# Sliding-window scores as 64-row matmul pairs with the ALiBi terms in the exponentials' bias, and a moved GLA output step

### What is the reference?

```python
s_band = einsum('bnikgd,bnjkd->bkgnij', qb, kband) * scale      # own and previous 128 keys
s_meta = einsum('bnikgd,bmkd->bkgnim', qb, km) * scale          # 16 meta keys
valid = (dist_band >= 0) & (dist_band < WINDOW) & (kj >= 0)
s_band = where(valid, s_band - slope * dist_band, NEG_INF)
s_meta = s_meta - slope * dist_meta
p = softmax(concat([s_meta, s_band, sink]))[..., :-1]
o_real = p[..., :16] @ vm + p[..., 16:] @ vband
...
o = concat([o_s, rms_norm(o_g) * silu(r_g)]);  h = LN(ALPHA * h + o @ w_out)
h = LN(ALPHA * h + (silu(h @ w_gate) * (h @ w_up)) @ w_down)
```

### What does the change do?

The queries and keys of the two key-value heads now lie in the two halves of the partitions, and a score matmul contracts 64 rows only. One step `sc` for each tile makes all four products (own and previous keys, two heads), in pairs on rows 0 to 63 and 64 to 127, into four banks. ALiBi and the sink leave the matmuls: ALiBi is a bias of the exponential for each partition, one value for each head, so each 512-column exponential becomes four of 128 columns. The exponentials of the second head are a step `se` of their own, half of a SwiGLU chunk later. The meta scores become step `mt`: four accumulating matmuls of 128 columns with block-shaped keys, one exponential of 128x128, and one 260-column matmul for each key-value head in `pv` in place of four of 65. The sink is added to the denominators on VectorE. In `tile_steps` the GLA output `o` comes right behind the first `pv`, and `m1`, `ot`, `og`, `mk` and the second `pv` stand elsewhere. Copies of projected queries and keys into SBUF go by 128 partitions in one instruction instead of two of 64.

```diff
+    c["ab"] = np.concatenate([slopes * (a[:, None] - 64.0), slopes * (a[:, None] - 192.0)], axis=1)
+    c["ind"] = np.repeat(np.eye(8), 16, axis=0)
+    dist = 128.0 * np.arange(32)[None, None, :] + 80.0 - np.arange(16)[None, :, None]
+    c["mb"] = (-slopes[:, None, None] * dist).reshape(128, 32)
     return c
...
@@ -83,14 +71,12 @@
 def tile_steps(b, j):
 
     half = ("half", 0, 0)
-    s = [("sc", b, 2 * j), half]
+    s = [("sc", b, j), half, ("se", b, j), ("mt", b, j), half, ("mk", b, 2 * j), ("kt", b, j), ("am", b, j), half]
+    s += [("ot", b, j - 1)] if j > 0 else []
     s += [("m1", b, j - 2)] if j > 1 else []
-    s += [half, ("mk", b, 2 * j), ("kt", b, j), ("am", b, j), half]
-    s += [("ot", b, j - 1)] if j > 0 else []
-    s += [half, ("pv", b, 2 * j), half]
+    s += [half, ("pv", b, 2 * j), ("o", b, j), half]
     s += [("op", b, j - 1), ("n1", b, j - 1)] if j > 0 else []
-    s += [("sc", b, 2 * j + 1), half, ("mk", b, 2 * j + 1), ("o", b, j), half]
-    s += [("og", b, j), half] + ([("pv", b, 2 * j + 1), half] if j < 3 else [half, ("pv", b, 2 * j + 1)])
+    s += [half, ("mk", b, 2 * j + 1), half, ("og", b, j), ("pv", b, 2 * j + 1), half, half]
     return s
...
@@ -111,9 +97,9 @@
 FIRST = """
         xl10 c000 ln00 t000 ln01 c001 t001 m000 m001 c002 xl11 ln02 c003 ln03 xl12 t002 t003 m002 m003 ml00 lo00 km00 gl00
         lg00 vs00 xl13 lg01 k00 sp00 cs00 cu00 kg00 vg00 qg00 cs01 cu01 qg01 vg01 kg01 ln10 m010 q00 ln11 q01 q02 ln12 rg00 kt00 am00
-        rg01 m011 ln13 mk00 q03 o00 am01 sc00 kt01 sc01 c010 pv00 c011 sc02 am02 mk01 mk02 o01 sc03 og00 kt02 pv01 t010 ot00
-        mk03 m012 og01 t011 pv02 c012 c013 am03 o02 m013 pv03 op00 n100 sc04 t012 ot01 sc05 mk04 pv04 t013 c100 m100 mk05 og02
-        op01 sc06 pv05 sc07 kt03 mk06 n101 o03 pv06 ot02 k10 mk07 og03 c101 m101 t100 op02 pv07 vs10 n102 ot03 q10 m102 op03
+        rg01 m011 ln13 mk00 q03 o00 am01 sc00 se00 mt00 kt01 c010 pv00 c011 mk01 pv01 sc01 se01 mt01 am02 mk02 o01 og00 kt02 t010 ot00
+        mk03 m012 og01 t011 pv02 c012 c013 am03 o02 m013 pv03 op00 n100 sc02 se02 mt02 t012 ot01 mk04 pv04 t013 c100 m100 mk05 og02
+        op01 sc03 se03 mt03 pv05 kt03 mk06 n101 o03 pv06 ot02 k10 mk07 og03 c101 m101 t100 op02 pv07 vs10 n102 ot03 q10 m102 op03
         t101 c102 n103 q11 m103 q12 vg10 c103 t102 t103 q13 gl10 gg00 gp00 gg01 lg10 lg11 gp01 sp10 cs10 cs11 cu10 kg10 vg11 cu11 qg10
         kg11 qg11 gg02 gp02 rg10 gg03 rg11 gp03
 """
...
@@ -230,9 +216,9 @@
     freed = [-4, -3, -2, -1]
     for n, step in enumerate(order):
         kind, b, i = step
-        k = NBANK.get(kind, 0) - (i % 2 if kind == "sc" else 0)
-        if b == 0 and kind in ("sc", "pv", "op"):
-            banks[step] = {"sc": [4, 5, 6][:3 - i % 2], "pv": [7], "op": [4 + 2 * (i % 2), 5 + 2 * (i % 2)]}[kind]
+        k = NBANK.get(kind, 0)
+        if b == 0 and kind in ("sc", "op"):
+            banks[step] = {"sc": [4, 5, 6, 7], "op": [4 + 2 * (i % 2), 5 + 2 * (i % 2)]}[kind]
             continue
         if kind in NBANK_META and b == 0 and (kind not in ("lg", "cu", "kg") or i == 1) and (kind != "rg" or i == 0):
             k += NBANK_META[kind]
...
@@ -312,15 +295,17 @@
         TOK = [sb(f"TOK{i}", [128, D], F32) for i in range(12)]
         HB = [sb(f"HB{i}", [128, D], BF16) for i in range(2)]
         HT0 = sb("HT0", [128, 8, TB], BF16)
-        HMT = sb("HMT", [128, 8, 16], BF16)
+        HMT = sb("HMT", [128, 8, 128], BF16)
         HT1 = sb("HT1", [128, 8, TB], BF16)
-        QST = sb("QST", [128, 8, TB], BF16)
-        KST = sb("KST", [128, 2, 640], BF16)
+        QST = sb("QST", [128, 4, TB], BF16)
+        KST = sb("KST", [128, 640], BF16)
         VS = sb("VS", [128, 5, 2, 65], BF16)
-        KMT = sb("KMT", [128, NT, 2, 16], BF16)
-        VM = sb("VM", [128, 2, 65], BF16)
+        KMZ = sb("KMZ", [128, 4, 144], BF16)
+        VMZ = sb("VMZ", [128, 8, 65], BF16)
+        VMT = sb("VMT", [128, 2, 64], F32)
         PT = [sb(f"PT{i}", [128, 2, TB], BF16) for i in range(2)]
-        PTM = sb("PTM", [128, 2, TB], BF16)
+        PTM = sb("PTM", [128, 2, 128], BF16)
+        DEN = sb("DEN", [128, 2, 4], F32)
         RDEN = sb("RDEN", [128, 2, 4], F32)
         AT = sb("AT", [128, NFC, TB], BF16)
         SGF = [sb(f"SGF{i}", [128, TB], F32) for i in range(2)]
...
@@ -799,41 +778,36 @@
                         mm_group(o[:, :], [(OT[i % 2][:, kk, :], W_OUT[:, kk, hf * 512:(hf + 1) * 512])
                                            for kk in range(8)]).then_inc(p_op, 1)
                 elif kind == "sc":
-                    n, j, k = 8 * b + i, i // 2, i % 2
-                    t = 4 * b + j
-                    qv = QST[:, 4 * k:4 * k + 4, j * 128:(j + 1) * 128]
-                    n0 = 2 * n - min(n, 2)
-                    on.wait_ge(m_aug, 48)
-                    on.wait_ge(a_q, 8 * b + 8)
-                    on.wait_ge(a_k, 2 * b + 2)
+                    t, nt = T, 1 if T == 0 else 2
+                    n0 = max(4 * t - 2, 0)
+                    on.wait_ge(a_q, 4 * b + 4)
+                    on.wait_ge(a_k, b + 1)
+                    for m in range(nt):
+                        for k in range(2):
+                            rows = slice(64 * k, 64 * k + 64)
+                            o = bank(bk[2 * m + k], a_pt, n0 + nt * k + m + 1)
+                            pe.matmul(o[:, :], lhsT=KST[rows, 128 * (i + 1 - m):128 * (i + 2 - m)], rhs=QST[rows, :, tc], start=True,
+                                      stop=True).then_inc(p_sc, 1)
+                elif kind == "mt":
+                    on.wait_ge(a_q, 4 * b + 4)
                     on.wait_ge(a_meta, A_META["km"])
-                    own = bank(bk[0], a_pt, n0 + 1)
-                    prev = bank(bk[1], a_pt, n0 + 2) if t > 0 else None
-                    pe.matmul(own[:, :], lhsT=KST[:, k, 128 + 128 * j:256 + 128 * j], rhs=qv, start=True, stop=True).then_inc(p_sc, 1)
-                    if t > 0:
-                        pe.matmul(prev[:, :], lhsT=KST[:, k, 128 * j:128 + 128 * j], rhs=qv, start=True, stop=True).then_inc(p_sc, 1)
-                    if k == 0:
-                        met = bank(bk[2], a_ptm, n + 2)
-                        for h in range(2):
-                            ins = pe.matmul(met[32 * h:32 * h + 32, :], lhsT=KMF[:, 32 * t + 16 * h:32 * t + 16 * h + 32],
-                                            rhs=QST[:, 4 * h:4 * h + 4, j * 128:(j + 1) * 128], start=True, stop=True)
-                        ins.then_inc(p_sc, 1)
+                    o = bank(bk[0], a_ptm, T + 1)
+                    mm_group(o[:, 0:128], [(KMF[:, 128 * g:128 * g + 128], QST[:, g, tc]) for g in range(4)]).then_inc(p_mt, 1)
                 elif kind == "pv":
                     n, j, k = 8 * b + i, i // 2, i % 2
                     t = 4 * b + j
-                    n0 = 2 * n - min(n, 2)
                     on.wait_ge(d_pt, n + 1)
-                    on.wait_ge(a_ptm, n + 1)
+                    on.wait_ge(a_ptm, t + 1)
                     on.wait_ge(d_vs, b + 1)
                     on.wait_ge(d_meta, D_META["vs"])
                     on.wait_ge(d_set, NDSET)
                     pb = bank(bk[0], d_ost, n + 1)
+                    pe.matmul(pb[:, 0:260], lhsT=PTM[:, t % 2, :], rhs=VMZ[:, 4 * k:4 * k + 4, :], start=True, stop=False)
                     for g in range(4):
                         o, gc = pb[:, g * 65:(g + 1) * 65], slice(g * 128, (g + 1) * 128)
-                        pe.matmul(o, lhsT=PT[k][:, 0, gc], rhs=VS[:, j + 1, k, :], start=True, stop=False)
                         if t > 0:
                             pe.matmul(o, lhsT=PT[k][:, 1, gc], rhs=VS[:, j, k, :], start=False, stop=False)
-                        ins = pe.matmul(o, lhsT=PTM[:, k, gc], rhs=VM[:, k, :], start=False, stop=True)
+                        ins = pe.matmul(o, lhsT=PT[k][:, 0, gc], rhs=VS[:, j + 1, k, :], start=False, stop=(g == 3))
                     ins.then_inc(p_pv, 1)
                 elif kind == "gg":
                     n = b * NFC + i
...
@@ -931,20 +907,18 @@
                 elif kind == "k":
                     on.wait_ge(p_k, b + 1)
                     if b > 0:
-                        on.wait_ge(a_k, 2 * b)
-                        on.wait_ge(p_sc, 20 * b - 2)
-                        act.activation(out=KST[0:64, :, 0:128], in_=KST[0:64, :, 512:640], func=AF.Copy).then_inc(a_kp, 1)
+                        on.wait_ge(a_k, b)
+                        on.wait_ge(p_sc, 16 * b - 2)
+                        act.activation(out=KST[:, 0:128], in_=KST[:, 512:640], func=AF.Copy).then_inc(a_kp, 1)
                         on.wait_ge(a_kp, b)
+                    act.activation(out=KST[:, 128:640], in_=PB[bk[0]][:, :], func=AF.Identity, bias=bias(C_K), scale=1.0).then_inc(a_k, 1)
+                elif kind == "km":
+                    on.wait_ge(p_meta, P_META["km"])
+                    on.wait_ge(g_set, 1)
                     for k in range(2):
```

(133 more changed lines are left out.)

67 lines of the change are left out of this document (20 added, 47 removed).

### Where does the old version spend its time?

One profiled execution on the slowest core, in us unless ns is written; L12 is line 12 of the kernel. 1 busy time (PEld: TensorE's weight loads), 2 busy tenths in 40 slices (PEclk: granted clock), 3 DMA queues, 4 the chain that ended last, 5 costly groups with the idle time before them and its releaser, 6 DMA issues.

```text
span 1511.5 us, 26951 instructions; the slowest of 8 cores (1504.2 to 1511.5 us)
## 1 busy us (share of the span) xinstructions
PE 1461.2 (97%) x9024; PEld 764.5 (51%) x9024; DVE 990.4 (66%) x1799; ACT 561.9 (37%) x1052; POOL 237.9 (16%) x244
## 2 busy tenths in 40 slices
PE   4979999989999999999999999999999999999997
PEld 2545554446445555446544564544644456544444
DVE  6676567656676767667675776666767676762735
ACT  4376433352333433334343343335233343331110
POOL 5121112210111101112011111012001110110202
PEclk9989999999999999999999999999999999999999
DMA  9983998966433563345633464334633354334643
GB/s 182 239 219 87 183 221 200 208 210 211 138 108 126 167 220 101 107 139 174 210 101 110 138 211 164 103 121 153 233 122 99 127 169 164 103 108 143 196 165 124
DMA packets 65569, 238.16 MB, mean 158 GB/s; under 512 B 7550, under 2 KB 7806, under 8 KB 65304
## 3 DMA queue, kind: packets, MB, share of 16 engines
q1 hardware_dynamic: 55068, 198.65, 40.2%
q0 software_dynamic: 10368, 37.79, 12.4%
HBM read 220.71 MB, written 38.80 MB: 172 GB/s over the span
## 4 chain that ended last, share of the span: by engine, by line
PE 87%; DMA 6%; DVE 2%; issue 2%; ACT 1%; POOL 1%; SPq 0%; DVEq 0%; ACTq 0%; POOLq 0%
PE PB L623 60%; PE PB L863 16%; DMA wd_s<-WS 3%; PE PB L653 1%; DMA WS<-w_fd 1%; DMA gu_s<-WS 1%; PE PB L880 1%; PE PB L694 1%; PE PB L812 1%; PE PB L814 1%; PE PB L818 1%; PE PB L833 1%; PE PB L761 0%; PE PB L836 0%; PE PB L835 0%
## 5 line engine op out<-in xcount | busy, mean ns | idle before, releaser
L623 PE MATMUL PB<-HT,WS 128*128 128x512 bf16 x3216 | 733.4, 380 | 4.8 <-DMA WS<-wi_s 4.6
L623 PEld LDWEIGHTS PB<-HT,WS 128*128 128x128 bf16 x3216 | 306.7, 98 | 359.9 <-issue 26.8
L863 PE MATMUL PB<-WS,AT 128*128 128x512 bf16 x1328 | 297.1, 379 | 0.2 <-DVE AT L1308 0.2
L567 POOL TENSOR_TENSOR LNS<-LNS,C 128x1 f32<-128x1 f32 (+1 forms) x97 | 141.0, 1453 | 970.6 <-DVE LNS L1078 968.8
L1059 ACT ACTIVATE SGF<-PB 128x512 f32<-128x512 f32 x176 | 105.1, 597 | 357.0 <-PE PB L623 351.5
L1300 DVE SCALAR_TENSOR_TENSOR SGF<-SGF,PB 128x512 f32<-128x512 f32 x176 | 120.6, 685 | 165.0 <-ACT SGF L1059 163.9
L863 PEld LDWEIGHTS PB<-WS,AT 128*128 128x128 bf16 x1328 | 126.9, 98 | 145.1 <-issue 3.8
L1308 DVE SCALAR_TENSOR_TENSOR AT<-SGF,PB 128x512 bf16<-128x512 f32 x176 | 120.2, 683 | 45.5 <-PE PB L623 41.8
L1091 DVE SCALAR_TENSOR_TENSOR TOK<-TOK,LNS,LNC 128x1024 f32<-128x1024 f32 x93 | 119.0, 1280 | 21.7 <-POOL LNS L567 21.6
L929 ACT ACTIVATE HT<-PB 128x1024 bf16<-128x1024 bf16 x64 | 64.9, 1025 | 162.1 <-PE PB L653 161.9
L1081 DVE SCALAR_TENSOR_TENSOR TOK<-TOK,LNS,LNC 128x1024 f32<-128x1024 f32 x96 | 122.4, 1275 | 0.4 <-ACT LNC L894 0.4
(11 more groups left out here) (157 smaller groups left out, 1392.5 us busy)
## 6 DMA issues: line engine op xcount, KB each, us to landing
WS<-gu_s SPq DMA_DIRECT2D x154, 512.0 KB, 3.7
WS<-wd_s SPq DMA_DIRECT2D x77, 512.0 KB, 3.3
WS<-wi_s SPq DMA_DIRECT2D x57, 512.0 KB, 4.0
TOK<-x SPq DMA_DIRECT2D x32, 512.0 KB, 6.2
out<-TOK POOLq DMA_DIRECT2D x28, 512.0 KB, 4.8
WS<-w_gu POOLq DMA_DIRECT2D x16, 512.0 KB, 10.0
gu_s<-WS SPq DMA_DIRECT2D x16, 512.0 KB, 10.7
WS<-w_fd POOLq DMA_DIRECT2D x11, 512.0 KB, 10.8
```

Of the source, the lines that this page charges most:

```text
L567: pool.tensor_tensor(out=L[:, 20:21], in0=L[:, 20:21], in1=C32[0:L.shape[0], C_NH:C_NH + 1], op=ALU.pow).then_inc(g_rs, 1)
L623: ins = pe.matmul(o, lhsT=l, rhs=r, start=(idx == 0), stop=(idx == n - 1))
L863: ins = pe.matmul(PB[own + j][:, 0:n], lhsT=AT[:, fc, j * 128:(j + 1) * 128], rhs=W[:, w0:w0 + n], start=(fc == 0), stop=(fc == NFC - 1))
```

### How fast was the old version?

| | |
|---|---|
| time, median (lowest) of 3 | 1517.15 us (1515.02) |
| profiled execution: its time, span of the slowest core | 1513.22 us, 1511.5 us |
| PE busy / DVE busy / ACT busy | 97% / 66% / 37% |
| share of PE in the chain that ended last | 87% |
| 60 to 120 us: PE, DVE, ACT busy | 45.42, 47.51, 41.56 us of 60 |
| one exponential of 128x512 (L1039), mean | 594 ns, 64 of them |
| both exponentials of the meta scores of a tile (L1048) | 1.18 us |
| eight matmuls with 32 output rows and 512 columns each (L683), start to start of what follows | 678.11 to 678.65 us |
| eight matmuls of 128 columns in turn (L770, L772), start to start | about 0.055 us (734.44, 734.50, 734.55, 734.61 ...) |

### Did it help?

The kernel now needs 4.3% more time.

The changed kernel takes 1.0432 times as long as the one before (95% interval 1.0394 to 1.047): 1579 and 1584 us beside 1516 us. I had forecast 1506. The profiled execution took 1583.64 us, its slowest core 1582.1 us.

A forecast was written before the change was run, and what follows sets the result against it. The prediction took TensorE, busy for 74.00 of 74.00 us, to bound the attention stage. From 1516 us it took off 13 for the scores and added 3 for what is given back: 1506 us, range 1496 to 1519.

The forecast's parts named there:

- the allowance for what is given back: Later blocks: 0 to 0.15 us a tile, 2 us in all, for key transposes awaiting exponentials; first block 1 us.
- In the attention stage only TensorE's time or a new hole in its stream counts.: Attention stage: TensorE, busy 74.00 of 74.00 us, sets the time; only its time removed or a new hole matters.
- Scores and meta scores fall from 1.28 to 0.87 us, 0.41 us a tile, 13 us in all.: Score and meta matmuls: 64-row pairs run side by side, saving 0.41 us for each of 32 tiles, 13 us.
- PV costs the same.: PV matmuls: twelve take 0.37 us; eight, with one of 260 columns, take 0.36, so nothing gained.
- ScalarE needs 0.28 us for a 128-column exponential and has room.: ScalarE, each tile: sixteen exponentials and one for meta make 4.8 us against 3.6 before; it has room.
- A four-bank step that waits for late banks at every tile would cost 0.5 us each: Score step: late banks at every tile, 0.5 us each, cancel the gain, giving 1522 us; no separate chance given.
- the way to the other side: Score matmuls: array halves don't overlap, or late banks cost 0.5 us a tile; 1522 us, no separate chance given.
- The first block costs 1 us.: First block: TensorE is not full, so the fuller ScalarE may cost 1 us; fewer copies give some back.

### Why was the prediction wrong?

The forecast was 1506 us, 10 us faster; the kernel takes 1579 to 1584, 4.3% longer. Its gain was real and rightly sized; it looked for what would be given back on the wrong engines.

**The main cause is the order of work on VectorE, not the scores.** The step that failed is the allowance for what is given back: 3 us in all, for ScalarE, the PSUM banks and the first block, and nothing for a wait on VectorE. Measured were 44.7 us of waits on a mask that VectorE makes, where there were 2.6 before. The new order leaves TensorE 3.45 us of work between the output projection and the second PV, where it had 6.28, because the second head's scores (0.43), the GLA output (0.67) and one half chunk (1.73) were moved out. VectorE has to do the residual sum, the norm and a SwiGLU product in that interval before it reaches the mask that PV reads, and ends 5.4 us after the projection. TensorE stands still for 2.02 us at three tiles of each of seven blocks, 44.7 us with the one in the first block, and runs at half speed for some 3.4 us behind some of these holes. Two runs from opposite sides show it: with the mask alone moved ahead of the norm the changed kernel took 1536.7 us, 1.017 times the kernel before instead of 1.043, and with the new order alone put on the old scores the old kernel went from 1511.8 to 1569.5 us, with 45.4 us of the same wait.

Point by point:

- *In the attention stage only TensorE's time or a new hole in its stream counts.* Right. But new holes were looked for at ScalarE and at the PSUM banks only. Of VectorE only the busy share was looked at (49.74 of 74 us). A busy share says nothing of how long one chain is, and this chain had a margin of 0.9 us before: mask ready at 760.13, PV at 761.03. The three moved steps cost 2.83 us of cover, which could have been read from the trace of before and the diff.
- *Scores and meta scores fall from 1.28 to 0.87 us, 0.41 us a tile, 13 us in all.* Right. Four score matmuls take 0.54 us, or 0.64 with what is lost ahead of them, where they took 0.86, meta 0.22 where it took 0.42, and the first tile of a block, which has no hole, falls from 18.57 to 18.17 us. With mask and GLA normalisation moved ahead of the norm and the second PV half a chunk earlier, the second and third fall from 22.47 and 22.46 to 22.15 and 22.01. The Trainium skill, page "TensorE: Matmul & The Clock Gate", section "Part 3: Packing small matmuls — row/col tiling", says that matmuls on different row strips of the array overlap; two pairs in 0.54 us agree with it. The Trainium skill, page "TensorEngine Tiling (Array Packing)", section "Key Properties", says that changing the tiling mode drains the engine. The trace agrees in that some 0.1 us goes on each side of the step: 0.31 us in place of 0.22 from the start of the matmul ahead of it, and 0.54 us for two pairs of 0.22.
- *PV costs the same.* Right: 0.35 us against 0.37.
- *ScalarE needs 0.28 us for a 128-column exponential and has room.* Right in the later blocks: sixteen in 4.26 us, and the transpose of the GLA keys waits for them 1.3 us in all.
- *A four-bank step that waits for late banks at every tile would cost 0.5 us each* was named as the way to the other side. The mechanism exists, but was not what made the change slow: behind the 2 us holes it cannot be seen, and only at the first tile of six blocks does the fourth score matmul wait 0.41 us. Once the mask was moved it cost 0.66 us at three tiles of a block (the step took 1.20 us), and moving the GLA normalisation and the second PV as well took it away: from 1536.7 to about 1525 us.
- *The first block costs 1 us.* Wrong: 12.6 us (on core 0 tile 4, the first of the second block, starts at 193.01 instead of 180.37). Three runs with the same first block and other orders behind it have it at 190.34 to 192.33. With the old scores and the old first block it stayed at 179.33, so the loss comes with the new scores, their banks and the list that goes with them. TensorE is busy for 40.09 us out of 60 there where it was for 47.98, at a mean granted clock of 0.80 instead of 0.97 (windows view, core 0, before and after):

```profile
80.00:140.00 60.00, 47.98 (x426) 28.44 (x426) 49.73 (x107) 43.69 (x91) 14.45 (x17) 0.97 0.55 123
```

```profile
80.00:140.00 60.00, 40.09 (x321) 25.00 (x327) 41.55 (x99) 38.79 (x117) 10.57 (x15) 0.80 0.50 115
```

The longest of the new waits in it is that of the second tile's key transpose:

```profile
88.54 0.37 PE L733 MATMUL PB<-C,KTT 128*128 128x128 bf16 x2 [3.74 <-DVE U L1220]
```

The four score banks there are 4 to 7, so PV and meta scores have moved into banks 0 to 3, and the transpose falls on a bank (3) that the state update still reads. Two more new waits end with ScalarE's exponential of the meta scores, which stands behind sixteen short ones of the scores (PE's timeline, then ScalarE's, core 0):

```profile
97.90 0.38 PE L759 MATMUL PB<-VG,KHZ 128*128 128x128 bf16 x4 [2.50 <-ACT PTM L1022]
...
114.51 0.27 PE L805 MATMUL PB<-VMZ,PTM 128*128 128x260 bf16 x1 [2.56 <-ACT PTM L1022]
```

```profile
109.86 4.25 ACT L1016 ACTIVATE PT<-PB,C 128x128 bf16<-128x128 f32 x16
113.88 0.49 ACT L1022 ACTIVATE PTM<-PB,C 128x128 bf16<-128x128 f32 x1
```

These two, 5.1 us, are more than the one wait on the transpose. So the fuller ScalarE and the sharing of the banks are both seen in the waits. How much of the 12.6 us is due to either, or to the new list, is not shown: no kernel was run that changes one of them alone. The first block is the larger part of what the kernel with mask, GLA normalisation and second PV moved still loses (1524 to 1526 us beside 1511).

The account for core 0, 59.5 us: the first block 12.6; tiles 4 to 28 +42.0, of which 18 holes of 2.02 us are 36.4, five stretches of 3.4 us at half speed against one before 6.8 (4 x 3.41 / 2), and the scores -9.8 (24 x 0.41); about 0.3 us at each hole beyond the wait itself (24.34 - 22.47 + 0.41 - 2.02), 5; the 3.6 us that are left are about the size of two small waits that come once in each of six blocks, of the fourth score matmul for a bank and of the key transpose for the exponentials (waits view, core 0, 3.8 us in all); the last block and the end 4.9.

```profile
PE PB L789 <- DVE G L1192: 2.5, 6, 0.4
PE PB L733 <- ACT PT L1016: 1.3, 6, 0.2
```

### What carries over to other kernels?

Before steps are moved in a software pipeline, take every product that TensorE waits for and write down two numbers from the trace: when the engine that makes it is done, and when TensorE asks for it. The difference is the margin of that chain; add up the TensorE work that the new order takes out of the interval, and compare. Do it for each in-order queue, also for the ones that the profile shows two thirds busy, and after each repair again: here the division behind the mask was next.

### What was not expected of the hardware?

- Behind holes of 2 us in a stream that is otherwise full the granted clock of TensorE fell to half (from 2.4 to 1.2 GHz) for 3.4 us, though not each time. Behind 21 such holes in the later blocks, cores 0 to 3 of the changed kernel show 3 to 5 such stretches, and the cores of the kernel with the new order on the old scores 6 to 9. With the holes at 0.3 us, or gone, none of these is left; some cores have one in the second block, behind a wait of more than 2 us for weights, as in the kernel before. In time it is much the smaller part: on core 0 6.8 us beside 36.4 us of idling.
- Stretches of 5 to 8 us at a granted clock of 0.81 came up on cores 4 to 7 of one profiled execution, 30 to 48 us in all, and in no other profile. The Trainium skill, page "TensorE: Matmul & The Clock Gate", section "Seeing it yourself", tells of a peak-current limit that takes a whole die to 13/16 (0.81) of the clock. A die is one half of the chip. Five of the stretches are on all four cores of one die, which fits; three more are on cores 4 and 5 alone, which does not. What set them off is not shown.
- ScalarE's short exponentials overlap: one is recorded with a mean of 415 ns, but sixteen back to back take 4.26 us, 0.27 us each.
